# Weighted values in halves of the output partitions, f32 keys for blocks 3 to 7, and no pad mask, in an eight-core decoder layer

## The diff under test

`weigh` makes two matmuls of 64 output partitions (one head each, its own 16 of every 32 columns) where it made one of 128 over both heads' columns. The keys of blocks 3 to 7 are kept as plain f32 in `k_tail` (one f32 product with a new f32 copy of the queries, `q_tail`), and only the first 400 places are still split in two f32r parts. The projections of the keys are cut 400 + 320 + 320 instead of 352 + 352 + 336. The mask matmuls for the empty places in front (`pad`) are gone.

```diff
+WHOLE_KEYS = 3
+K_SPLIT = N_META + P * WHOLE_KEYS
+Q_WHOLE = PW - 2 * OWN * WHOLE_KEYS
...
-    k_hl = [at(f"k_hl{p}", [P, 2, LP], F32R, KR + p * 2 * LP * 4) for p in range(PAIRS)]
+    k_hl = [at(f"k_hl{p}", [P, 2, K_SPLIT], F32R, KR + p * KHALF) for p in range(PAIRS)]
+    k_tail = [at(f"k_tail{p}", [P, LP - K_SPLIT], F32, KR + p * KHALF + 2 * K_SPLIT * 4) for p in range(PAIRS)]
+    q_tail = at("q_tail", [P, PAIRS, Q_WHOLE], F32, Q_AT_END)
...
-    K_CUTS = [(0, 352), (352, 352), (704, 336)]
+    K_CUTS = [(0, K_SPLIT), (K_SPLIT, 320), (K_SPLIT + 320, 320)]
...
+    def halved(u):
+        return UNITS[u][0] == "k" and UNITS[u][2] == 0
...
+            pool.wait_ge(x_lo_done, len(X_PARTS))
+            nc.gpsimd.memset(q_tail[:], 0.0).then_inc(consts_made, 1)
...   split_k (GpSimd) and k_high (ScalarE) now only for units that are halved(u)
...   queries_hi
+                    nc.scalar.activation(q_tail[r, :, :].rearrange("p a (b t) -> p a b t", t=2 * OWN)[..., j * OWN:(j + 1) * OWN],
+                                         psum[r, 4, :].rearrange("p (a b t) -> p a b t", a=PAIRS, b=NB)[:, :, WHOLE_KEYS:, :],
+                                         ACT.Copy, scale=HD ** -0.5).then_inc(q_tail_made, 1)
...   save_k
-                if k_rank(u) >= 2:
-                    dve.wait_ge(k_lo_made, k_rank(u) - 1)
-                nc.vector.tensor_tensor(kf[:, k_rank(u) % 2, 0:w], psum[:, u % 2, 0:w], r_row[:, c0:c0 + w],
-                                        ALU.mult).then_inc(proj_free, 1)
+                if halved(u):
+                    if k_rank(u) >= 2:
+                        dve.wait_ge(k_lo_made, k_rank(u) - 1)
+                    dst = kf[:, k_rank(u) % 2, 0:w]
+                else:
+                    dst = k_tail[p][:, c0 - K_SPLIT:c0 - K_SPLIT + w]
+                nc.vector.tensor_tensor(dst, psum[:, u % 2, 0:w], r_row[:, c0:c0 + w], ALU.mult).then_inc(proj_free, 1)
...   logits
-                    pe.wait_ge(k_lo_made, 6 * (g + 1))
+                    pe.wait_ge(q_tail_made, 2)
+                    pe.wait_ge(k_lo_made, 2 * (g + 1))
+                    pe.wait_ge(proj_free, UNIT_ATTN if g == 0 else UNIT_CONV)
...
-                begun = pad(t) is not None
-                if begun:
-                    pe.wait_ge(pad_made, 3)
-                    r = trows(t)
-                    nc.tensor.matmul(psum[0:r, bank, 0:cols(t)], pad(t), ones_bf[0:r, 0:cols(t)], start=True, stop=False,
-                                     skip_group_check=True)
+                begun = False
...
+                        if b >= WHOLE_KEYS:
+                            ks = slice(keys(b).start - K_SPLIT, keys(b).stop - K_SPLIT)
+                            ins = nc.tensor.matmul(z, k_tail[p][:, ks], q_tail[:, p, Q_WHOLE - width(b):], start=False, stop=True,
+                                                   skip_group_check=True)
+                            continue
...   weigh
-                        ins = nc.tensor.matmul(psum[:, Y_BANK, (a + 1) * PW - width(b):(a + 1) * PW],
-                                               v_all[0:rows(b), b + 1, p * P:(p + 1) * P], piece(a_buf[:, t % 2, :], t, b, a),
-                                               start=(t % NT == 0 and b == TILES[0][0] and a == 0), stop=(b < 0),
-                                               skip_group_check=True)
+                        y = psum[:, Y_BANK, (a + 1) * PW - width(b):(a + 1) * PW].rearrange("p (c j t) -> p j c t", j=2, t=OWN)
+                        weight = piece(a_buf[:, t % 2, :], t, b, a).rearrange("p (c j t) -> p j c t", j=2, t=OWN)
+                        for j in range(2):
+                            ins = nc.tensor.matmul(y[HD * j:HD * (j + 1), j], v_all[0:rows(b), b + 1, p * P + HD * j:p * P + HD * (j + 1)],
+                                                   weight[:, j], start=(t % NT == 0 and b == TILES[0][0] and a == 0), stop=(b < 0),
+                                                   skip_group_check=True)
```

More of the change, by code:

```diff
@@ L72 @@
 ROW_OWN, ROW_META, ROWS = NB, NB + 1, NB + 2
-G_MIX, G_MLP, SCALE, TAPS, PAD0, PADM, NVEC = 0, 8, 16, 18, 24, 25, 26
+G_MIX, G_MLP, SCALE, TAPS, NVEC = 0, 8, 16, 18, 24
 def chunk_of(kind, f, j):
@@ L99, in trunk @@
     RB = region(LP * 4)
-    KF = region(2 * 352 * 4)
+    KF = region(2 * K_SPLIT * 4)
     RING = region(3 * 2 * CW * 4)
@@ L122, in trunk @@
     diag_lo = at("diag_lo", [P, LP], F32R, KR + 4096 + LP * 4)
-    k_hl = [at(f"k_hl{p}", [P, 2, LP], F32R, KR + p * 2 * LP * 4) for p in range(PAIRS)]
+    k_hl = [at(f"k_hl{p}", [P, 2, K_SPLIT], F32R, KR + p * KHALF) for p in range(PAIRS)]
+    k_tail = [at(f"k_tail{p}", [P, LP - K_SPLIT], F32, KR + p * KHALF + 2 * K_SPLIT * 4) for p in range(PAIRS)]
+    Q_AT_END = KR + 3 * KHALF + 2 * K_SPLIT * 4 + (LP - K_SPLIT) * 4
+    q_tail = at("q_tail", [P, PAIRS, Q_WHOLE], F32, Q_AT_END)
     q_hi = at("q_hi", [P, PAIRS, PW], F32R, QR)
@@ L128, in trunk @@
     x_tok = at("x_tok", [P, D], F32, RB)
-    kf = at("kf", [P, 2, 352], F32, KF)
+    kf = at("kf", [P, 2, K_SPLIT], F32, KF)
     ones = at("ones", [P, P], F32, KF)
@@ L205, in trunk @@
     stats = const("stats", [P, 16], F32)
-    pad_bf = const("pad_bf", [P, 2, P], BF16)
-    ones_bf = const("ones_bf", [P, BANK], BF16)
     assert cursor[0] <= nc.sbuf_usable_end, (cursor[0], nc.sbuf_usable_end)
@@ L279, in trows @@
         return rows(TILES[t % NT][-1])
-    def pad(t):
-        b = TILES[t % NT][-1]
-        return None if b > 0 else pad_bf[0:rows(b), 0 if b == 0 else 1, 0:rows(b)]
     def piece(view, t, b, a):
@@ L310, in chunk_unit @@
         return {"pool": POOL_AT, "k": K_AT}[kind] + i if kind in ("pool", "k") else CONV_AT + u - UNIT_CONV
+    def halved(u):
+        return UNITS[u][0] == "k" and UNITS[u][2] == 0
     def k_rank(u):
-        return sum(UNITS[i][0] == "k" for i in range(u))
+        return sum(halved(i) for i in range(u))
     def last_unit(n):
@@ L359, in trunk @@
         v_ready, v_saved = sem("v_ready"), sem("v_saved")
-        q_part, q_saved, q_turned, q_hi_made, q_lo_made = (
-            sem("q_part"), sem("q_saved"), sem("q_turned"), sem("q_hi_made"), sem("q_lo_made"))
+        q_part, q_saved, q_turned, q_hi_made, q_lo_made, q_tail_made = (
+            sem("q_part"), sem("q_saved"), sem("q_turned"), sem("q_hi_made"), sem("q_lo_made"), sem("q_tail_made"))
         proj_ready, proj_free, k_hi_made, k_lo_made = sem("proj_ready"), sem("proj_free"), sem("k_hi_made"), sem("k_lo_made")
         pooled_made, mixed_split = sem("pooled_made"), sem("mixed_split")
-        pad_made = sem("pad_made")
         z_ready, abs_made, exp_made, ln_made, sp_made, sp_split = (
@@ L488, in _ @@
             for u in range(UNIT_ATTN):
-                if UNITS[u][0] == "k":
+                if halved(u):
                     split_k(u)
             for u in units_in(-1):
-                split_k(u)
+                if halved(u):
+                    split_k(u)
             def add_later(t):
@@ L597, in queries_hi @@
                 act.wait_ge(q_turned, 1)
-                act.wait_ge(consts_made, 10)
+                act.wait_ge(consts_made, 11)
                 for j in range(2):
                     r = slice(HD * j, HD * (j + 1))
+                    nc.scalar.activation(q_tail[r, :, :].rearrange("p a (b t) -> p a b t", t=2 * OWN)[..., j * OWN:(j + 1) * OWN],
+                                         psum[r, 4, :].rearrange("p (a b t) -> p a b t", a=PAIRS, b=NB)[:, :, WHOLE_KEYS:, :],
+                                         ACT.Copy, scale=HD ** -0.5).then_inc(q_tail_made, 1)
                     nc.scalar.activation(q_hi[r, :, :].rearrange("p a (b t) -> p (a b) t", b=NB)[:, :, j * OWN:(j + 1) * OWN],
@@ L609, in _ @@
                     queries_hi()
-                if UNITS[u][0] == "k":
+                if halved(u):
                     k_high(u)
             for u in units_in(-1):
-                k_high(u)
+                if halved(u):
+                    k_high(u)
             nc.scalar.preload_act_table_set("natural_log_exp_and_others")
@@ L758, in _ @@
             nc.vector.tensor_copy(neg_tri[:], neg_f[:]).then_inc(tri_made, 1)
-            nc.vector.memset(ones_bf[:], 1.0).then_inc(pad_made, 1)
             dve.wait_ge(vec_loaded, 16)
-            for i, column in enumerate((PAD0, PADM)):
-                nc.vector.tensor_scalar(pad_bf[:, i, :], ident_bf[:], vec[:, column:column + 1], None, ALU.mult).then_inc(pad_made, 1)
             def own(n):
@@ L1354 @@
         shifted[pads:] = tokens[:LP - pads]
-        v = vecs.copy()
-        v[:max(pads - N_META, 0), PAD0] = MASKED
-        v[:min(pads, N_META), PADM] = MASKED
         rows = np.zeros((ROWS, P, D), np.float32)
@@ L1365 @@
         head[:, ATTN:HEAD_G] = xt[:, 0, :HEAD_X]
-        head[:, HEAD_G:] = v[:, G_MIX:G_MIX + KT]
+        head[:, HEAD_G:] = vecs[:, G_MIX:G_MIX + KT]
         in_maps.append({"head": head, "xt": xt,
```

(2 more changed lines are left out.)

## What the kernel has to compute

```python
u = rms_norm(h, g_mix) @ w_in
c_b, c_c, c_x, p_in, q, k, v = split(u)
# attention, per block of 128 queries, over all keys up to the block's end
z = einsum("bhqd,bhkd->bhqk", qb, kb) * HEAD_DIM ** -0.5
mask = arange(end)[None, :] < arange(start, end)[:, None]
log_keep = where(mask, log_sigmoid(-z), 0.0)
between = cumsum(log_keep, axis=3, reverse=True) - log_keep
a = where(mask, exp(log_sigmoid(z) + between), 0.0)
y_attn = einsum("bhqk,bhkd->bhqd", a, v)
y_conv = c_b * causal_dwconv(c_c * c_x, w_conv)
y_pool = multiscale_pool(p_in, w_pool, pool_scale)
h = h + concatenate([y_conv, y_pool, y_attn]) @ w_out
h = h + square(relu(rms_norm(h, g_mlp) @ w_up)) @ w_down
out = rms_norm(h, g_final)[:, N_META:]
```

## Where the time went without the edit

| what | value |
|---|---|
| median of 3 runs | 283.65 us (283.32 to 285.12) |
| profiled execution, its time | 284.05 us |
| profiled execution, span of the slowest core | 282.3 us |
| span of the eight cores | 279.0 to 282.3 us, clock 0.989 to 0.997 |
| TensorE busy (matmul) | 271.0 us, 96% |
| weight loads / VectorE / ScalarE / GpSimd busy | 227.7 / 187.7 / 177.3 / 32.0 us |
| chain that ended last | PE 82%, DMA 10%, DVE 3%, ACT 3% |

### Profiler output for the unedited kernel

One profiled execution on the slowest core, in us unless ns is written; L12 is line 12 of the kernel. 1 busy time (PEld: TensorE's weight loads), 2 busy tenths in 40 slices (PEclk: granted clock), 3 DMA queues, 4 the chain that ended last, 5 costly groups with the idle time before them and its releaser, 6 DMA issues.

```text
span 282.3 us, 3876 instructions; the slowest of 8 cores (279.0 to 282.3 us)
## 1 busy us (share of the span) xinstructions
PE 271.0 (96%) x1424; PEld 227.7 (81%) x1424; DVE 187.7 (66%) x255; ACT 177.3 (63%) x250; POOL 32.0 (11%) x49
## 2 busy tenths in 40 slices
PE   6699999999999999999999999999999999999991
PEld 2588888679999999999988875678888888888870
DVE  3367516166832333567997866799999887988883
ACT  3476867665222271347475775768998697787862
POOL 6000000010023232224214230000000000000000
PEclk9999999999999989999999999999999999999998
DMA  6999999079702110022500199999999999999801
GB/s 145 304 330 317 350 293 346 33 181 301 264 0 74 34 43 2 0 74 91 210 0 2 46 322 304 341 343 340 292 286 333 333 344 346 323 295 351 310 8 74
DMA packets 17074, 59.18 MB, mean 210 GB/s; under 512 B 2320, under 2 KB 2448, under 8 KB 17056
## 3 DMA queue, kind: packets, MB, share of 16 engines
q1 hardware_dynamic: 17056, 58.94, 64.3%
HBM read 58.41 MB, written 0.52 MB: 209 GB/s over the span
## 4 chain that ended last, share of the span: by engine, by line
PE 82%; DMA 10%; DVE 3%; ACT 3%; issue 1%; ACTq 0%; DVEq 0%
PE psum L1111 19%; PE psum L1012 14%; PE psum L1255 14%; PE psum L1278 9%; DMA raw<-w_all 6%; PE psum L1140 5%; PE psum L1183 4%; PE psum L1106 3%; PE psum L1154 3%; DMA x_raw<-xt 3%; PE psum L1201 2%; PE psum L1060 2%; PE psum L1171 2%; DVE rc_lo L728 2%; PE psum L1044 1%; PE psum L1107 1%
## 5 line engine op out<-in xcount | busy, mean ns | idle before, releaser
L728 DVE TENSOR_TENSOR rc_lo<-raw,rc_hi 128x1024 fp32r<-128x1024 f32 x49 | 57.3, 1219 | 8.0 <-ACT rc_hi L538 7.8
L728 DVE TENSOR_TENSOR rb_lo<-raw,rb_hi 128x1024 fp32r<-128x1024 f32 x39 | 47.0, 1225 | 19.5 <-ACT rb_hi L538 19.0
L1111 PE MATMUL psum<-xt_hl,rb_hi 128*128 128x352 f32 (+2 forms) x224 | 52.6, 321 | 0.3 <-DVE kf L805 0.3
L538 ACT ACTIVATE rc_hi<-raw 128x1024 fp32r<-128x1024 f32 x49 | 49.1, 1050 | 3.3 <-DMA raw<-w_all 3.0
L538 ACT ACTIVATE rb_hi<-raw 128x1024 fp32r<-128x1024 f32 x39 | 40.2, 1053 | 12.7 <-PE psum L1111 9.5
L1111 PEld LDWEIGHTS psum<-xt_hl,rb_hi 128*128 128x128 f32 x224 | 38.6, 191 | 0.5 <-issue 0.4
L1012 PE MATMUL psum<-wv_hi,xt_hl 128*128 128x512 f32 x112 | 35.1, 393 | 0.7 <-DVE xt_hl L745 0.7
L1111 PE MATMUL psum<-xt_hl,rb_lo 128*128 128x352 f32 (+2 forms) x112 | 35.6, 318 | 0.0
L1012 PEld LDWEIGHTS psum<-wv_hi,xt_hl 128*128 128x128 f32 x112 | 21.1, 188 | 5.8 <-issue 1.1
L1012 PE MATMUL psum<-wv_lo,xt_hl 128*128 128x512 f32 x56 | 22.0, 392 | 0.0
L1111 PEld LDWEIGHTS psum<-xt_hl,rb_lo 128*128 128x128 f32 x112 | 21.3, 190 | 0.0
(11 more groups left out here) (197 smaller groups left out, 530.7 us busy)
## 6 DMA issues: line engine op xcount, KB each, us to landing
raw<-w_all SPq DMA_DIRECT2D x91, 512.0 KB, 13.9
row<-x_rows SPq DMA_DIRECT2D x9, 512.0 KB, 6.8
x_raw<-xt SPq DMA_DIRECT2D x7, 520.0 KB, 12.2
x_tok<-x_rows SPq DMA_DIRECT2D x1, 512.0 KB, 5.0
g_final_b<-g_final SPq DMA_DIRECT2D x1, 512.0 KB, 12.5
out<-o_buf SPq DMA_DIRECT2D x2, 256.0 KB, 2.2
head<-head SPq DMA_DIRECT2D x1, 396.0 KB, 3.2
x_raw<-xt SPq DMA_DIRECT2D x1, 256.0 KB, 6.2
```

The costliest lines, as they stand in the source:

```text
L538: nc.scalar.activation(parts(n)[0], raw[raw_slot(n)][:], ACT.Copy).then_inc(hi_done, 1)
L728: nc.vector.tensor_tensor(lo, raw[raw_slot(n)][:], hi.bitcast(F32), ALU.subtract).then_inc(lo_done, 1)
L1111: ins = nc.tensor.matmul(dst, w, x, start=(k == 0 and i == 0), stop=(k == KT - 1 and i == len(passes) - 1))
```

## Expected

The prediction took TensorE to bound the attention, with VectorE close behind. Its terms, 2.2 + 0.9 + 0.7 - 0.5, gave about 3.3 us saved and a forecast of 280.4 us, range 277.8 to 283.8.

## Timing with the edit

The edit saved 1.4% of the run time.

| | before | after |
|---|---|---|
| median | 283.49 us (283.27 to 285.12, 4 runs) | 279.99 us (279.82 to 280.54, 4 runs) |
| ratio | | 0.9864 (95% interval 0.9836 to 0.9891) |
| profiled execution, time / span | 284.05 / 282.3 us | 280.15 / 278.4 us |
| median span of the eight cores | 279.95 us | 275.55 us |
| TensorE / VectorE / GpSimd busy, slowest core | 271.0 / 187.7 / 32.0 us | 267.3 / 185.4 / 27.3 us |

The account below looks back on a forecast made before the run.

Parts of the forecast that it names:

- The plain f32 keys: Logits of blocks 3 to 7: four instructions replace six, about 1.1 us less per group, 2.2 us in all.
- The pad mask: Logits: the four pad matmuls go, at most 0.38 us each, say 0.9 us less together.
- fewer key copies on ScalarE and GpSimd relieve engines that do not bound: Attention: fewer key copies only relieve ScalarE and GpSimd, which do not bound; no gain was counted.
- The weighing: Weighing: instructions double, 72 to 144, with half-cost loads; stays near 11 us, less perhaps 0.5 to 1 us.
- overlap a little: Weighing: halves going to different output partitions may run partly together, saving perhaps 0.5 to 1 us.
- The waits: Attention: VectorE has only 0.7 us of slack in 10, so 0.5 us is taken off for new waits.
- The way to the end: Almost all gain precedes the last logits, which release four weight buffers; MLP DMA starts earlier, so the saving should reach the end.
- The other side: Weighing: 64-column matmuls still at 0.11 us, 11 to about 16 us, kernel near 285.5 us; slower by over 1%: 0.08.
- the sum of 3.3 us: Whole kernel: logits 2.2, pad matmuls 0.9 and weighing 0.7, minus 0.5 for waits, about 3.3 us saved.

## Afterwards

### Why the prediction was right, and where its sum was not

**The cause of the outcome.** The kernel went from 283.49 to 279.99 us because TensorE, which paces the attention, has less to do there: the stretch from the first logits to the last weighing fell from 75.75 to 71.63 us. By single parts in that stretch: plain f32 keys alone 1.53 us and the weighing in halves alone 1.58 us; both together, with only the pad mask put back into the finished change, 3.18 us; and the mask the other 0.94 of the 4.12 us.

**The plain f32 keys** were predicted at 2.2 us less in the logits. Their blocks gave 2.1 us: the first four tiles (blocks 7 to 2) went from 4.44 to 3.48 us, and in the second group of head pairs the tile of blocks 7, 6, 5 from 2.16 to 1.47, block 4 from 0.75 to 0.50 and block 3 from 0.76 to 0.56 us. The reasoning held: narrow matmuls with 128 weight columns follow each other every 0.11 us whatever their width, so four instructions for six save a third. By the Trainium skill, page "TensorE: Matmul & The Clock Gate", section "LDWEIGHTS (loading the stationary operand)", a load takes its columns divided by 1.2, in ns, that is an estimate of 107 ns for 128 columns and 53 ns for 64; by that rule the traces agree, with 0.11 us for full-width and 0.055 us for half-width narrow matmuls that follow each other in the same half. It is these distances that agree: the loads' own records last 190 and 136 ns.

**The pad mask** was predicted at 0.9 us. The size was right (0.94 us), but only in company: taken out alone it gave 0.16 us. The step "fewer key copies on ScalarE and GpSimd relieve engines that do not bound" failed. VectorE does bound the kernel before once TensorE moves ahead: between about 127 and 148 us it waits for nothing, and one of its casts took 1.11 us beside a key copy of GpSimd that had started 0.03 us before it. With the key copies gone the cast took 0.40 us, and VectorE waited for TensorE right behind it, 0.66 us with the f32 keys alone and 0.26 us in the finished change. By these rows the 0.7 us of the cast are worth about 0.45 us in the change (an estimate, 0.71 less 0.26 us of waiting) and next to nothing with the keys alone. The Trainium skill, page "SBUF — State Buffer", section "Who interferes with whom", says that VectorE in its two-port modes, which a cast can use, contends with GpSimd for a shared pair of ports, and that whoever issues first holds it for its whole instruction. The trace agrees in the main: the cast ended 0.24 us after the key copy, where 0.40 us would be a whole cast. No run took that copy away by itself, so its 0.7 us is read from the rows and not isolated. It is also only half of the difference: of the 0.8 us between the mask's worth in company and alone, 0.5 us arise in the first group of head pairs and 0.3 us in the second, where TensorE waited for what VectorE makes for the suffix sums (`sp`, 0.39 us at one weight load) and no key copy runs; what freed that place was not tried.

**The weighing** was the term that was mis-sized: 0.5 to 1 us predicted, 2.4 us measured inside it (10.25 to 7.9 us), 1.6 us net. The prediction held that two halves would "overlap a little". For the narrow blocks that overlap is the whole gain: twelve full-width matmuls took 1.28 us, 24 half-width ones 1.32 us with the halves one after the other, and 0.83 us with the halves alternating. The alternating order is worth 0.87 us of the stretch. The Trainium skill has such an overlap in "TensorE: Matmul & The Clock Gate", section "Measured speedup vs the span model" (three 32-column tiles side by side, 512 columns streamed, ran 2.38 times as fast); here, with two halves, f32 and blocks of 32 to 96 columns, the gain was 1.6 times. A piece as large, 0.95 us in its two places against 0.88 us for the narrow blocks, is the meta tile with 16 rows of weights: it went from 1.05 to 0.58 us in either order; why its full-width form was so slow beside the 0.68 to 0.78 us of the same width with 128 rows was not tried.

The halves also cost something that the prediction did not have. With them alone, `suffix_sums` became 0.08 to 0.10 us longer in eleven of the thirteen slots (one tile each) in which a weighing follows it, 1.0 us in all; the distance counts up to the first half-width matmul. In two slots it did not (1.45 to 1.44 us, 1.92 to 1.92 us). That it is the change of width, and why two slots are spared, was not isolated. The ten tiles between the first and the meta tile of each group won 0.6 us by the halves and paid 0.8 us in this way, so there the split lost; halves in the other four tiles alone were not tried.

**The waits** were taken off at 0.5 us. They are 1.0 us: with part of VectorE's convolution left out the change's stretch fell from 71.63 to 70.63 us, 0.8 us of it at two waits for VectorE. The prediction saw the engine (9.29 of 10 us busy) and halved the price.

**The way to the end.** That most of the gain lies ahead of the last logits, which release four weight buffers, was right: they start 3.35 us earlier from the first ones (58.93 to 55.58 us), and all eight cores take 105.3 to 105.4 us behind the stretch. That the saving reaches the end is not sure for every kernel. With the halves alone the last weights came late on five of eight cores, up to 107.0 us behind the stretch, and the kernel's time showed no difference (0.9997, 0.9952 to 1.0041) although its attention was 1.6 us shorter. Its last logits start only 0.96 us earlier, which leaves 0.6 us less for the weights; but in the whole change it is 0.8 us less (4.12 against 3.35 us) and no core was late. The last weights landed 108.5 to 111.3 us after the last logits with the halves alone, 108.3 to 110.5 us before and 106.6 to 109.2 us with the change. Single late cores (106.8 to 108.0 us) are also in the profiles of the f32 keys alone, of the mask out alone and of the other order of the halves, which ran on the same chip as the halves alone; the two kernels profiled on another chip, with the mask back and with less work on VectorE, had none above 106.1 us. What makes the weights late, and whether it is that chip, stays open.

**The other side.** The way to a slower kernel, 64-column matmuls still paced at 0.11 us each, did not come true: they took 0.055 us at most in the narrow blocks. Its sum was also off: by the prediction's own terms it ends near 286 us and not at 285.5.

Three errors nearly cancelled: about 1.7 us too little for the weighing itself, nothing for the 1.0 us that it costs in `suffix_sums`, and 0.5 us too little for waits. That the sum of 3.3 us came so near the measured 3.5 us is partly luck. The sizes read from rows, of the keys and the mask, were better than the two that were guessed.

### What to carry to other kernels

Where narrow matmuls are paced by their weight loads, count loads and columns loaded, not products; and if an output splits in halves of the partitions, issue the halves alternately, since in one order the split was worth nothing for the narrow blocks and in the other a third. When TensorE is the pace and another engine is at 93%, look at that engine's timeline for operations that are longer than their twins: a VectorE cast beside a GpSimd copy took 1.11 us instead of 0.40, in a place where VectorE held TensorE back. A switch between full and half width may cost too (here about 0.09 us in most places), so compare piece by piece what a split wins with that. A part that is tried alone and shows nothing may be good behind another one.

### What else the runs showed of the hardware

The slowest cores carry clock losses that lie outside the work the change took out. Columns: stretch, matmul, weight load, VectorE, ScalarE, GpSimd, granted clock, DMA share, GB/s. Before, core 5: the clock fell to its lower level (0.50 of 2.4 GHz, so 1.2 GHz) for about 3 us, after 22 us in which the engine had no idle time; that core's stretch was 77.36 instead of 75.75 us.

```profile
102.00:104.00 2.00, 2.00 (x17) 1.99 (x17) 0.46 (x1) 1.91 (x5) 0.00 (x0) 0.77 0.00 0
104.00:106.00 2.00, 2.00 (x9) 2.00 (x9) 1.86 (x6) 1.91 (x5) 1.46 (x3) 0.50 0.00 0
```

After, core 7: the engine was idle for over 2 us while data came in, then ran mostly at the lower level, and its first logits started at 101.4 us where the other cores' started at 97.6 to 99.2 us.

```profile
12.00:16.00 4.00, 1.76 (x8) 1.33 (x8) 1.99 (x2) 1.99 (x3) 0.00 (x0) 0.96 1.01 313
16.00:20.00 4.00, 4.00 (x13) 3.14 (x12) 3.26 (x4) 2.94 (x5) 0.00 (x0) 0.61 0.97 299
```

The first kind was seen on five of sixteen cores (before, and before without the pad mask) and on none of the 48 of the six other kernels profiled, one of which is the same program as before up to its first weighing; so it is left open whether the change avoids it.
